# FFN first chunk in four accumulators, mixer LayerNorm by halves, unread TensorE products between the boundary sums

**Trace summary.** The page is one execution under the profiler, slowest core; times in us unless marked ns, Lnnn a source line. Parts: engine busy times, 40 slices in busy tenths (PEclk is TensorE's granted clock), DMA queues, the critical chain, the costliest instruction groups (busy, mean ns, idle before and its releaser), DMA issues.

```text
span 1121.4 us, 16954 instructions
## 1 busy us (share of the span) xinstructions
PE 1054.8 (94%) x6865; PEld 929.0 (83%) x6865; DVE 903.8 (81%) x1499; ACT 422.4 (38%) x566; POOL 38.9 (3%) x56
## 2 busy tenths in 40 slices
PE   1899999989999899999999999999999989999994
PEld 1899989977865799999989989998787569999994
DVE  6798999989975798988877998798797578755555
ACT  0445334312462334333333443332236333333331
POOL 1000000003000100000000000000300010000000
PEclk9999999989999899999979999999999989999998
DMA  9899998972351588898955886887225156564540
GB/s 367 277 327 310 345 306 301 313 217 75 95 188 38 188 296 288 308 325 286 338 189 190 302 303 196 287 317 199 78 89 203 55 188 233 181 220 148 196 151 37
DMA packets 184504, 250.82 MB, mean 224 GB/s; under 512 B 25372, under 2 KB 133216, under 8 KB 183404
## 3 DMA queue, kind: packets, MB, share of 16 engines
q1 hardware_dynamic: 184428, 249.76, 65.2%
HBM read 248.69 MB, written 1.05 MB: 223 GB/s over the span
## 4 chain that ended last, share of the span: by engine, by line
PE 79%; DVE 14%; issue 2%; ACT 2%; DMA 2%; SPq 0%; POOL 0%; POOLq 0%; DVEq 0%; ACTq 0%
PE PS L547 13%; PE PS L548 13%; PE PS L549 13%; PE PS L654 8%; PE PS L573 6%; PE PS L577 6%; PE PS L576 6%; PE PS L879 2%; DVE w_in_lo L1052 2%; PE PS L661 2%; PE PS L739 2%; DVE acc L980 2%; DMA xn<-in_ada_w_dram 2%; DVE qk_tanh L980 1%; DVE w_out_lo L1057 1%
## 5 line engine op out<-in xcount | busy, mean ns | idle before, releaser
L547 PE MATMUL PS<-u_hi,w_in_hi 128*128 128x256 f32 x1408 | 399.8, 284 | 7.2 <-DVE u_lo L1011 4.4
L549 PE MATMUL PS<-u_hi,w_in_lo 128*128 128x256 f32 x1408 | 400.1, 284 | 0.0
L548 PE MATMUL PS<-u_lo,w_in_hi 128*128 128x256 f32 x1408 | 399.3, 284 | 0.0
L547 PEld LDWEIGHTS PS<-u_hi,w_in_hi 128*128 128x128 f32 x1408 | 270.6, 192 | 10.2 <-issue 5.5
L548 PEld LDWEIGHTS PS<-u_lo,w_in_hi 128*128 128x128 f32 x1408 | 269.3, 191 | 1.6
L549 PEld LDWEIGHTS PS<-u_hi,w_in_lo 128*128 128x128 f32 x1408 | 268.7, 191 | 0.0
L1052 DVE TENSOR_TENSOR w_in_lo<-w_in_ring,w_in_hi 128x2048 fp32r<-128x2048 f32 x88 | 201.5, 2289 | 31.8 <-ACT w_in_hi L1665 31.6
L1665 ACT ACTIVATE w_in_hi<-w_in_ring 128x2048 fp32r<-128x2048 f32 x88 | 168.1, 1914 | 1.3 <-DMA w_in_ring<-in_ffn_w_dram 1.3
L573 PE MATMUL PS<-w_out_hi,h_parts 128*128 128x512 f32 x352 | 144.8, 411 | 7.1 <-DVE h_parts L1046 7.1
L1658 ACT ACTIVATE arena<-PS 128x256 f32<-128x256 f32 x88 | 33.9, 385 | 301.3 <-PE PS L549 301.2
L1673 ACT ACTIVATE w_out_hi<-w_out_ring 128x1024 fp32r<-128x1024 f32 x88 | 88.6, 1055 | 146.4 <-PE PS L577 146.4
(11 more groups left out here) (302 smaller groups left out, 1068.6 us busy)
## 6 DMA issues: line engine op xcount, KB each, us to landing
w_in_ring<-in_ffn_w_dram SPq DMA_DIRECT2D x88, 1024.0 KB, 7.7
arena<-in_ada_w_dram SPq DMA_DIRECT2D x30, 2048.0 KB, 8.5
w_out_ring<-in_ffn_w_dram SPq DMA_DIRECT2D x44, 1024.0 KB, 6.6
w_in_ring<-in_w_in_dram SPq DMA_DIRECT2D x6, 1024.0 KB, 6.8
w_in_ring<-in_w_in_dram SPq DMA_DIRECT2D x10, 512.0 KB, 4.9
w_out_ring<-in_w_out_dram SPq DMA_DIRECT2D x4, 1024.0 KB, 9.7
w_in_ring<-in_w_in_dram SPq DMA_DIRECT2D x2, 2048.0 KB, 9.4
w_in_ring<-in_w_out_dram SPq DMA_DIRECT2D x4, 1024.0 KB, 6.2
```

What stands on the lines that cost most here:

```text
L547: pe.matmul(y, hi, u_hi[:, kt, :], start=(i == 0), stop=False)
L548: pe.matmul(y, hi, u_lo[:, kt, :], start=False, stop=False)
L549: mm = pe.matmul(y, lo[:, kt, half, :], u_hi[:, kt, :], start=False, stop=(i == KT - 1))
```

**Old kernel.**

- median of three runs: 1121.68 us (1121.27 to 1126.46)
- profiled execution: 1123.7 us, span 1121.4 us
- PE (TensorE matmul) busy: 1054.8 us, 94%
- DVE (VectorE) busy: 903.8 us, 81%
- ACT (ScalarE) busy: 422.4 us, 38%
- granted TensorE clock, mean: 0.971 of full
- chain that ended last: PE 79%, DVE 14%, issue 2%, ACT 2%, DMA 2%

**Computes.**

```python
def _swiglu(u, w13, w2):
    a, g = jnp.split(u @ w13, 2, axis=-1)
    return (jax.nn.silu(a) * g) @ w2

cs = jax.nn.silu(c)
for l in range(DEPTH):
    mod = (cs @ ada_w[l] + ada_b[l]).reshape(bn, N_SUB, 3, D_MODEL)
    shift, scale, gate = mod[:, :, 0, None], mod[:, :, 1, None], mod[:, :, 2, None]
    u = x * (1.0 + scale[:, 0]) + shift[:, 0]
    y = _swiglu(u, ffn_w13[l, 0], ffn_w2[l, 0])
    x = _layer_norm(ALPHA * x + 0.5 * gate[:, 0] * y, ln_g[l, 0], ln_b[l, 0])
    u = x * (1.0 + scale[:, 1]) + shift[:, 1]
    y = _hybrid_mixer(u, w_in[l], w_out[l], ...)
    x = _layer_norm(ALPHA * x + gate[:, 1] * y, ln_g[l, 1], ln_b[l, 1])
    u = x * (1.0 + scale[:, 2]) + shift[:, 2]
    y = _swiglu(u, ffn_w13[l, 1], ffn_w2[l, 1])
    x = _layer_norm(ALPHA * x + 0.5 * gate[:, 2] * y, ln_g[l, 2], ln_b[l, 2])
```

**Patch.**

- In the first chunk of each FFN (`first_in`) TensorE goes by u tile in the order 0, 4, 1, 5, 2, 6, 3, 7; each tile is multiplied into four PSUM accumulators (two tiles by two halves) with the high weights, as that tile is rounded. The 32 products with the low weights come last, tile 0's 16, then tile 1's 16. u is rounded and split one tile at a time, not in pairs. The mixer's first product also waits per u tile.
- The transposes go to banks 0 to 3, so they wait until all outputs there are read; the `ada` sums go to bank 6.
- In the mixer's LayerNorm the second token half is taken by column halves; both low parts of the next weights are made ahead of it.
- `keep_busy` puts 128x384 products that nothing reads (ident by dist, into bank 5) between the sums, and after the transposes that lead into an FFN. Two `ada` sums (blocks 20, 21) move from the layer boundary into a chunk.

```diff
--- before.py
+++ after.py
@@ -82,12 +82,14 @@
 ADA = {(0, 0): dict(zip(range(11), range(0, 11))), (0, 1): dict(zip(range(10), range(12, 22))),
        (1, 0): dict(zip((0, 1, 2, 3, 4, 7, 8, 9), range(22, 30))), (1, 1): dict(zip((0, 1), (30, 31)))}
 
-SUM_ORDER = (0, 1, 6, 7, 8, 9, 2, 3, 4, 5, 10, 11, 12, 13, 18, 19, 14, 15, 16, 17, 20, 21, 24, 25, 22, 23, 26, 27, 28, 29, 30, 31)
+SUM_ORDER = (0, 1, 6, 7, 8, 9, 2, 3, 4, 5, 10, 11, 12, 13, 18, 19, 20, 21, 14, 15, 16, 17, 24, 25, 22, 23, 26, 27, 28, 29, 30, 31)
 SUMMED = {n: i + 1 for i, n in enumerate(SUM_ORDER)}
-IN_CHUNK = (0, 1, 6, 7, 8, 9, 12, 13, 18, 19, 24, 25, 30, 31)
-
-ACC_AT = dict(zip((2, 3, 4, 5, 14, 15, 16, 17, 20, 21, 22, 23, 26, 27, 10, 29), (2, 3, 4, 5, 2, 3, 4, 5, 6, 7, 2, 3, 4, 5, 1, 1)))
+IN_CHUNK = (0, 1, 6, 7, 8, 9, 12, 13, 18, 19, 20, 21, 24, 25, 30, 31)
+
+ACC_AT = dict(zip((2, 3, 4, 5, 14, 15, 16, 17, 22, 23, 26, 27, 10, 29), (2, 3, 4, 5, 2, 3, 4, 5, 2, 3, 4, 5, 1, 1)))
 TURN_ORDER = [0, 1, 4, 5, 2, 3, 6, 7]
+U_ORDER = [0, 4, 1, 5, 2, 6, 3, 7]
+KEEP_BUSY = True
 HT = T // 2
 TABLE_STEPS = (1, 2, 4, 8, 16, 32, 64)
...
@@ -216,8 +218,7 @@
         hs, hn = (work_flat[:, 1536 + 512 * k:2048 + 512 * k].rearrange("p (t h e) -> p t h e", t=2, h=H) for k in range(2))
         sc = sb("sc", [P, 384])
 
-        accs = [acc, acc_2, sig_o[:, :, :].rearrange("p a n -> p (a n)"), qk_tanh[:, 0:AW], qk_tanh[:, AW:2 * AW], arena[:, 4096:4608],
-                rot_flat[:, 0:AW], rot_flat[:, AW:2 * AW]]
+        accs = [acc, acc_2, sig_o[:, :, :].rearrange("p a n -> p (a n)"), qk_tanh[:, 0:AW], qk_tanh[:, AW:2 * AW], arena[:, 4096:4608]]
         m8 = sb("m8", [P, 2, 8])
         small = sb("small", [P, 32, 8])
         PS = ctx.enter_context(nc.psum_tensor("PS", [P, 8, 512], F32))
@@ -501,18 +502,27 @@
                 mm = pe.transpose(PS[:, 2, l * 72:(l + 1) * 72], ab_rows[:, l, :], ident[0:72, 0:72])
             mm.then_inc(sem("consts_turned"), 1)
 
-            def turn(src, l, s):
-
+            def turn(src, l, s, between=0):
+
+                if s is not None:
+                    pe.wait_ge(sem("y_read"), l * 12 + 4 * s + 8)
                 for tt in range(2):
                     if s is not None:
                         pe.wait_ge(sem("xn_act"), l * 6 + (2 * s + tt + 1))
                         if tt == 1:
                             pe.wait_ge(sem("xn_dve"), l * 3 + (s + 1))
                     for j in TURN_ORDER:
-                        mm = pe.transpose(PS[:, 4 + j // 2, (j % 2) * T + tt * P:(j % 2) * T + (tt + 1) * P],
+                        mm = pe.transpose(PS[:, j // 2, (j % 2) * T + tt * P:(j % 2) * T + (tt + 1) * P],
                                           src[:, tt, j * P:(j + 1) * P], ident[:, :])
                         if tt == 1:
                             mm.then_inc(sem("x_turned"), 1)
+                    if tt == 0:
+                        keep_busy(between)
+
+            def keep_busy(count):
+
+                for _ in range(count if KEEP_BUSY else 0):
+                    pe.matmul(PS[:, 5, 0:384], ident[:, :], dist[:, :], start=True, stop=True)
 
             def ada_sum(n, out):
 
@@ -529,19 +539,48 @@
                     pe.wait_ge(sem("prm_ready"), 1 if n < ADA[1, 0][0] else 2)
                 pe.matmul(PS[:, 7, :], ones[:, :], acc[:, :], start=True, stop=True).then_inc(sem("ada_summed"), 1)
 
+            def first_in(l, f):
+
+                slot = ff_group(f, 0) % 2
+                tile = ff_tile(l, f, 0)
+                pe.wait_ge(sem("h_done"), tile + 2)
+                pe.wait_ge(sem("mod_ready"), ((0, 3), (5, 8))[l][f])
+                if l == 0 and f == 0:
+                    pe.wait_ge(sem("mod_step"), 4)
+
+                def accumulator(ft, half):
+                    return PS[:, 4 + 2 * ft + half, 0:T]
+
+                for i, kt in enumerate(U_ORDER):
+                    pe.wait_ge(sem("uT_split"), (2 * l + f) * 8 + (i + 1))
+                    for ft in range(2):
+                        if i == 0:
+                            pe.wait_ge(sem("w_in_high"), tile + (ft + 1))
+                        for half in range(2):
+                            hi = w_in_hi[ft][:, kt, half, :]
+                            pe.matmul(accumulator(ft, half), hi, u_hi[:, kt, :], start=(i == 0), stop=False)
+                            pe.matmul(accumulator(ft, half), hi, u_lo[:, kt, :], start=False, stop=False)
+                for ft in range(2):
+                    pe.wait_ge(sem("w_in_split"), tile + (ft + 1))
+                    lo = w_in_tile(w_in_lo, slot, ft)
+                    for half in range(2):
+                        for kt in range(KT):
+                            mm = pe.matmul(accumulator(ft, half), lo[:, kt, half, :], u_hi[:, kt, :], start=False, stop=(kt == KT - 1))
+                    mm.then_inc(sem("ag_ready"), 1)
+
             def ffn_chunk(l, f, c):
 
                 slot = ff_group(f, c) % 2
                 tile = ff_tile(l, f, c)
                 first, last = c == 0, c == CHUNKS - 1
-                for ft in range(2):
+                if first:
+                    first_in(l, f)
+                for ft in range(0 if first else 2):
                     pe.wait_ge(sem("w_in_split"), tile + (ft + 1))
                     pe.wait_ge(sem("h_done"), tile + (ft + 1))
                     lo = w_in_tile(w_in_lo, slot, ft)
                     for half in range(2):
                         for i, kt in enumerate(TURN_ORDER):
-                            if first and ft == 0 and half == 0 and i % 2 == 0:
-                                pe.wait_ge(sem("uT_split"), l * 8 + (4 * f + i // 2 + 1))
                             hi = w_in_hi[ft][:, kt, half, :]
...
@@ -553,12 +592,10 @@
                     pe.wait_ge(sem("consts_ready"), 3)
                     pe.wait_ge(sem("mod_step"), 4)
                     pe.wait_ge(sem("y_read"), 4)
-                if first:
-                    pe.wait_ge(sem("mod_ready"), ((0, 3), (5, 8))[l][f])
                 if c - 1 in ADA[l, f] and ADA[l, f][c - 1] in IN_CHUNK:
                     n = ADA[l, f][c - 1]
                     if gate_of(n) is None:
-                        ada_sum(n, PS[:, 6, 4 * n - 32:4 * n - 28])
+                        ada_sum(n, PS[:, 6, (4 * n) % 8:(4 * n) % 8 + 4])
                     else:
                         spread_gate(n)
 
...
@@ -614,10 +652,13 @@
                         mm = pe.transpose(PS[:, 7, (2 * k + t) * P:(2 * k + t + 1) * P],
                                           b_blk[:, k, 4 * t:4 * t + 4, :].rearrange("p a b -> p (a b)"), ident[:, :])
                 mm.then_inc(sem("bb_turned"), 1)
-                pe.wait_ge(sem("y_read"), l * 12 + 5)
+                if l == 0:
+                    pe.wait_ge(sem("mod_ready"), 1)
+                pe.wait_ge(sem("h_done"), l * 44 + 24)
                 early = ((2, 3, 4, 5), (22, 23, 26, 27))[l]
                 for i in range(2):
-                    ada_sum(early[i], PS[:, 0, 4 * i:4 * i + 4])
+                    ada_sum(early[i], PS[:, 6, 4 * i:4 * i + 4])
+                    keep_busy(1)
                 pe.wait_ge(sem("c_blk_ready"), l * 2 + 2)
                 pe.wait_ge(sem("bbT_ready"), l + 1)
...
@@ -625,18 +666,16 @@
                         mm = pe.transpose(PS[:, 7, (2 * k + t) * P:(2 * k + t + 1) * P], c_blk[:, k, t, :], ident[:, :])
                 mm.then_inc(sem("c_turned"), 1)
                 for i in range(2, 4):
-                    ada_sum(early[i], PS[:, 0, 4 * i:4 * i + 4])
-                if l == 0:
-                    pe.wait_ge(sem("mod_ready"), 1)
-                pe.wait_ge(sem("h_done"), l * 44 + 24)
+                    ada_sum(early[i], PS[:, 6, 4 * i:4 * i + 4])
+                    if i == 2:
+                        keep_busy(1)
+                turn(xn, l, 0)
+                pe.wait_ge(sem("mod_ready"), (2, 7)[l])
                 pe.wait_ge(sem("cT_ready"), l + 1)
-                turn(xn, l, 0)
-
-
-                pe.wait_ge(sem("uT_act"), l * 12 + 8)
-                pe.wait_ge(sem("uT_dve"), l * 12 + 8)
-                pe.wait_ge(sem("y_read"), l * 12 + 8)
-                pe.wait_ge(sem("mod_ready"), (2, 7)[l])
+
+                def u_made(kt):
+
+                    pe.wait_ge(sem("uT_act" if kt < 4 else "uT_dve"), l * 12 + 4 + kt % 4 + 1)
 
                 def z_out(name):
 
@@ -650,9 +689,11 @@
 
                 def z_feature(name, m, c0, w=P):
                     o = z_out(name)
-                    for kt in range(KT):
+                    for i, kt in enumerate(U_ORDER):
+                        if ZN[name] == 0:
+                            u_made(kt)
                         mm = pe.matmul(o[0:w, :], w_in_ring[(G_MIX + m) % 2][:, kt, c0:c0 + w], uT[:, kt, :],
-                                       start=(kt == 0), stop=(kt == KT - 1))
+                                       start=(i == 0), stop=(i == KT - 1))
                     mm.then_inc(sem("z_ready"), 1)
...
@@ -881,23 +922,26 @@
```

(167 more changed lines are left out.)

**Predicted.** TensorE was taken to bound the kernel, waiting for u at boundaries and then running slowly. Gains 2.8 + 4.3 + 0.4 - 5.5 + 4 made 6 us less: 1116 us, range 1108 to 1123 us.

**Outcome.** About level: a run takes 0.25% less time than it did.

| | before | after |
|---|---|---|
| median, 20 runs each | 1124.8 us (1121.1 to 1129.0) | 1121.4 us (1118.8 to 1125.7, one run aside) |
| ratio of the two | | 0.9975, 95% interval 0.9963 to 0.9987 |
| profiled execution | 1123.7 us, span 1121.4 us | 1119.3 us, span 1117.0 us |
| granted TensorE clock, mean | 0.971 | 0.984 |

The ratio makes the change 2.8 us faster (0.0025 x 1124.8); the two medians differ by 3.4 us. A second timing on another occasion gave 0.998 (0.9963 to 0.9997). The kernel before shows 1121.7 us in its first three runs and 1124.8 us over twenty; the ratios are used here. One of the twenty runs after took 1332.7 us at a clock of 0.751 and is left out of the ratio.

A forecast was written before the change was run, and what follows sets the result against it.

The forecast's parts named there:

- The forecast for the mixers: Into each mixer, the first product by u tiles saves 1.9 us, 0.5 us given back; two boundaries give 2.8 us.
- The forecast for the clock: After FFN and mixer boundaries, unread products keep full pace: 8 to 10 us, counted as 4 since it may fall anyway.
- The forecast for the FFNs: Into an FFN the first product starts earlier: 1.2 us saved three times, 0.7 us in the first FFN; 4.3 us together.
- the mixers' LayerNorm by halves: In the mixers, the halves give 0.4 us in all.
- The forecast for the late tile 0: In FFN first chunks, tile 0 finishes after 80 products, not 48; w2 products wait about 1.4 us, four times: 5.5 us.
- The strongest way to a slower result: Clock falls, unread products delay the first chunk, late tile 0 pushes VectorE's work behind in later chunks: 1126 us; slower 0.10.

The follow-up runs named there:

- the third trace: No edit: the changed kernel timed on one chip beside the kernel before and beside itself with the unread products off; 1123.1 us, ratio 0.998 (0.9963 to 0.9997).

**Why the prediction was wrong.**

I forecast 1116 us, 6 us less than before; the change is 2.8 us faster, with a ratio of 0.9975 (0.9963 to 0.9987). The direction and the range held, the size was less than half. The main cause of the outcome: starting the first product of each sub-block earlier, tile by tile, gains 2.0 to 2.3 us at nearly every boundary, and the first layer's mixer takes 3.8 to 5.0 us of the sum away, since VectorE cannot use the earlier start there. It has an ada block of 6 us to add up first, TensorE waits 2.3 to 2.6 us for VectorE's rotation of the S5 products, and the clock falls to 1.2 GHz after the wait, so that a projection of 3.7 us takes 5.5 to 5.9 us. With only that block moved behind the rotations the kernel took 1116.3 us, ratio 0.9917 (0.9894 to 0.9941), and neither the wait nor the slow projection was there. By the ratios that is 6.5 to 7.1 us less than the change, at least 2.5 us by the nearer ends of the intervals; the traces show 2.6 to 3.8 us of it in this mixer, and where the rest comes from is not shown. The second cause: the unread products, which I had counted at 4 us, brought nothing that the timing shows.

Step by step:

- The forecast for the mixers: the first product by tiles saves 1.9 us, less 0.5 us, twice, 2.8 us in all. This is the step that failed. The product did start earlier, by 2.3 us in layer 1 (248.55 to 246.21; 0.9 us in the third trace, where the clock had fallen ahead of it) and about as much in layer 2. But from the first FFN's last chunk to the last output products of mixer 1 the change lost 4.0, 3.8 and 5.0 us in its three traces, and 5.2 and 4.0 us in the two with the unread products off. I had looked at the wait that ended at the boundary and not at who came next: VectorE was busy 4.7 to 5.0 us of every 5 us there before the change, and it finished its share of u only 0.8 us earlier. Mixer 2 has no ada block at that place; over its whole length it gained 0.7, 0.5 and 0.3 us, so 1.6 to 2.0 us of the earlier start were lost there too, most of them in the first two traces at first output products of 4.7 and 5.0 us in place of 3.7 us. In the first trace of the change the two mixers come to 3.4 us lost, where 2.8 us of gain were forecast.
- The forecast for the clock: 8 to 10 us if the unread products keep it up, of which I counted 4. This term was too large as well. Timed side by side, the change took 1123.1 us and the same kernel without these products 1122.4 us, ratios 0.998 and 0.9973 with intervals that overlap. The mean clock does rise, 0.983 against 0.973, and where it holds a first FFN chunk gains: 1.5 to 1.9 us more than without them at layer 2's entry and 1.9 us at the last one. But a product takes 0.9 us at full clock and 1.5 to 1.6 us at half, and in one trace of the change the clock fell among them and layer 2 started 3 us later (19.4 us behind the last chunk's w2 products, in place of 16.3 us). That it can fall all the same was in the prediction; that this would cancel the whole term was not. Nor was it foreseen that the entry into the second FFN can keep its clock without them, as it did in one of the two traces with these products off. The Trainium skill, TensorE: Matmul & The Clock Gate, Part 1: The HAM clock gate, says that the array runs at half or full rate, by how busy it has been recently, and that the number of slow products of one kernel varies from run to run. The traces agree: the granted clock stands at 0.50 or 1.00 (a value between is the mean of a stretch with both), and the boundary between the layers ran at 1.00 in two traces of the same change and at 0.50 in a third.
- The forecast for the FFNs: the first product starts 1.2 us earlier, three times, and 0.7 us at the start, with 0.4 us for the mixers' LayerNorm by halves. Right in mechanism, too small in size: into both second FFNs 2.2 us were gained from the mixer's last output products to the first FFN product, mixer halves included, in all three traces, and 1.9 to 2.2 us with the unread products off. Layer 2's entry gained 2.0 us in two of them. The first FFN began 2.1 to 3.3 us earlier, but at its last chunk the lead was 0.1, 0.3 and -0.4 us: part was taken by the wait of the next step, part by two later waits for VectorE's hidden tiles (0.34 us at 71.9 us, and 0.61 in place of 0.26 us at 139.0 us in the first trace).
- The forecast for the late tile 0: VectorE subtracts weights before it forms tile 1, so the w2 products wait 1.4 us, four times. Right: the lead falls by 1.3 us in each of the four first chunks (2.30 to 1.00, 0.95 to -0.36, 2.71 to 1.39, 5.76 to 4.45 us), in every trace of every variant. It was not tried to undo it.
- Left out of the sum: the two ada sums that moved from the layer boundary into chunks. There they stand in line with dense work and cost 0.8 us each (lead -0.37 to -1.19 and -1.31 to -2.12 us).
- The strongest way to a slower result, with the clock down and VectorE pushed behind by the late tile 0, did not come: in the later chunks of the last three FFNs the lead stays level to 0.1 us, the two sums aside. In the first FFN alone VectorE falls behind a little, at the two waits just named. Otherwise VectorE was behind in the mixer, where it was not looked for.

How much of the first mixer's loss is the wait itself and how much the clock is not settled by the timings. The traces of the change speak for the clock as the larger part: its two slow stretches there, the projection and the first output products, are 3.5, 3.1 and 2.7 us too long, of 4.0, 3.8 and 5.0 us lost. Filling the waits with unread products, so that the projection took 3.7 us while VectorE's work was the same, left a loss of 0.7 us and brought the time to 1120.3 us, ratio 0.9948 (0.9934 to 0.9962), about 3 us less than the change. Moving the ada block brought 3.5 us more by the ratios, with intervals that just overlap, but the one trace of the filled kernel also lost its clock at the layer boundary, which cost it 3 us there and did not happen in the other's trace. What makes the first output products slow stays open: TensorE waits 2.28 us ahead of them in the kernel before too, where they take 3.7 us.

**What to carry to other kernels.**

An earlier start is worth only what the next engine in line can use: before counting it, follow the consumer (here VectorE's rotations) one stage further and see what it must finish first. Unread products that are to hold TensorE's clock stand in its queue ahead of the real work; here they took 1.5 to 1.6 us in place of 0.9 us in just those executions in which they failed, so time the kernel with them off before keeping them. When the gain is under half a per cent, a single pair of traces is read by stages, and its end times are not the result: one trace pair here showed 4.4 us, the ratio of the timed runs 2.8 us.

**What the runs showed of the hardware that was not expected.**

Where TensorE waited 2.3 to 2.6 us for the rotation in the first mixer, the granted clock fell to 0.50 1.2 to 2.1 us after the wait's end, in all five traces of the change and of it without the unread products (5.5 to 5.9 us for a projection of 3.7 us). It did not fall there when the wait was filled, nor when it was gone. Yet the length of a wait does not decide it alone: ahead of the first output products TensorE waits 2.28 us in the kernel before as well, and there the clock stayed at 1.00, as it did in the second mixer in both traces without the unread products; in the first two traces of the change it fell behind the same wait in both mixers. With that wait filled in both mixers, the clock fell for a while just ahead of it. In turn the entry into the second FFN held 1.00 in one execution without any unread product and fell to 0.50 in another of the same kernel. Single executions of one kernel spread over 5 to 9 us (1120.3 to 1125.2 us for the change on one chip, 1121.8 to 1130.5 us for the kernel before).
